# The second mixer in three groups of tokens instead of two, beside an expert gather

**Profiler page.** How to read it: one execution, slowest core, us unless ns; L and a number is a source line. 1 busy time by engine, 2 the same in 40 slices (tenths; PEclk the granted TensorE clock), 3 DMA queues, 4 the chain that set the end, 5 groups by cost and what they waited for, 6 DMA issues and landing times. The chain is left out here.

```text
span 2647.5 us, 25508 instructions
## 1 busy us (share of the span) xinstructions
PE 2159.9 (82%) x7994; PEld 1331.7 (50%) x7994; DVE 1657.7 (63%) x3429; ACT 1017.4 (38%) x2513; POOL 716.2 (27%) x619
## 2 busy tenths in 40 slices
PE   5999978897788697877868786757877877899898
PEld 4778755676333232322224453223333655688777
DVE  5674266536688988878456776747767545455434
ACT  4213346323343333333334344426433535333322
POOL 1020022001344454444434554435443100000000
PEclk8999988998899899898989999889889878899999
DMA  6764200221699999999999999999998522222132
GB/s 210 230 200 114 73 5 25 69 67 74 284 421 421 412 388 421 400 421 402 420 372 421 420 420 417 409 375 378 421 421 354 151 89 81 80 97 98 59 96 96
DMA packets 142971, 682.65 MB, mean 258 GB/s; under 512 B 19920, under 2 KB 36592, under 8 KB 74368
## 3 DMA queue, kind: packets, MB, share of 16 engines
q0 software_dynamic: 73728, 536.90, 49.2%
q1 hardware_dynamic: 69120, 144.27, 16.8%
HBM read 678.98 MB, written 2.10 MB: 257 GB/s over the span
## 5 line engine op out<-in xcount | busy, mean ns | idle before, releaser
L2093 PE MATMUL peer_Y<-peer_w,peer_diag 128*128 128x512 f32 x1792 | 904.3, 643 | 249.1 <-ACT peer_diag L2079 222.0
L2038 POOL DMA_INDIRECT peer_w<-in_peer_uv,peer_eidx x512 | 606.0, 1184 | 753.9 <-PE peer_Y L2093 465.4
L2047 DVE CUSTOM_DVE_ANT_0 peer_w<-peer_w,peer_xtok 128x1024 f32<-128x1024 f32 x512 | 620.3, 1222 | 209.7 <-DMA peer_w<-in_peer_uv,peer_eidx 206.4
L2093 PEld LDWEIGHTS peer_Y<-peer_w,peer_diag 128*128 128x128 f32 x1792 | 338.5, 202 | 763.4 <-ACT peer_diag L2079 458.5
L2071 ACT ACTIVATE peer_gel<-peer_dots 128x1 f32<-128x1 f32 x512 | 103.8, 203 | 722.8 <-DVE peer_dots L2047 720.5
L2079 ACT ACTIVATE peer_diag<-all_ident,peer_a 128x128 f32<-128x128 f32 x448 | 179.9, 402 | 17.1 <-PE peer_Y L2093 2.5
L2073 ACT ACTIVATE peer_a<-peer_gel,peer_gates 128x1 f32<-128x1 f32 x512 | 150.8, 295 | 16.7
L2583 PE MATMUL ffn_acc<-m2f_hs,ffn_cut 128*128 128x512 f32 x352 | 138.1, 392 | 9.4 <-DVE ffn_cut L2631 9.4
L2584 PE MATMUL ffn_acc<-m2f_hs,ffn_cut 128*128 128x512 f32 x352 | 137.9, 392 | 0.0
L2585 PE MATMUL ffn_acc<-m2f_hs,ffn_cut 128*128 128x512 f32 x352 | 137.7, 391 | 0.0
L951 ACT ACTIVATE p_cut<-m1h_raw 128x512 fp32r<-128x512 f32 (+2 forms) x96 | 58.1, 607 | 204.7 <-PE p_acc L898 120.2
(11 more groups left out here) (478 smaller groups left out, 3691.6 us busy)
## 6 DMA issues: line engine op xcount, KB each, us to landing
m_gates<-in_w_ada SPq DMA_DIRECT2D x48, 512.0 KB, 4.2
m2f_raw<-in_w_up SPq DMA_DIRECT2D x22, 1024.0 KB, 4.8
m1h_raw<-in_w_in SPq DMA_DIRECT2D x80, 256.0 KB, 3.0
m20h_raw<-in_w_in SPq DMA_DIRECT2D x48, 256.0 KB, 7.1
m22h_raw<-in_w_in SPq DMA_DIRECT2D x48, 256.0 KB, 2.8
m_down_ring<-in_w_down SPq DMA_DIRECT2D x22, 512.0 KB, 3.5
peer_w<-in_peer_uv,peer_eidx POOLq DMA_INDIRECT x512
m_out_ring<-in_w_out SPq DMA_DIRECT2D x16, 512.0 KB, 5.6
```

What stands on the lines that cost most here:

```text
L2038: pool.indirect_dma_start(self.w[:, n % self.RW].rearrange("p c n -> p (c n)"), None, self.uv_dram, bass.IndirectOffsetOnAxis(self.col(sel ...
L2047: dve.tensor_tensor_reduce(u, u, self.xtok[:, n // PICKS, :], 1.0, 0.0, ALU.mult, ALU.add, self.col(self.dots, n)).then_inc(self.dotted, 1)
L2093: ins = pe.matmul(self.Y[:, h, :], self.diag[:, i % self.RD, :], self.w[:, n % self.RW, 1, h * BANK:(h + 1) * BANK], start=(k == 0), stop= ...
```

**Old kernel.**

| | before |
|---|---|
| time, median of 3 | 2649.41 us (2647.06 to 2650.38) |
| profiled execution: its time, its span | 2649.24 us, 2647.5 us |
| PE busy | 2159.9 us (82%) |
| DVE busy | 1657.7 us (63%) |
| ACT busy | 1017.4 us (38%) |
| POOL busy | 716.2 us (27%) |
| gather DMA (q0) | 536.90 MB |
| other DMA (q1) | 144.27 MB |
| mean granted TensorE clock | 0.922 |

**Computes.**

```python
# PEER: each token picks 128 experts (8 heads x top 16) out of 16384
act = gelu(einsum('td,tkd->tk', xt, peer_u[it]))          # it: the picked experts' numbers
y = einsum('tk,tkd->td', gt * act, peer_v[it])
# second block, mixer: x is the sum after PEER
h = rms_norm(x, norm1_g) * (1 + sc1) + sh1
gq, gk, gv, gr, glr, aq, ak, av = split(h @ w_in)         # 1024 x 3088
y_gla = gla_group(...)        # causal recurrence over chunks of 64 tokens, state per head
y_att = dilated_attention_group(rms_norm(aq), rms_norm(ak), av)   # causal, 8 heads of 64
x = x + g1 * (concat(y_gla, y_att) @ w_out)               # 1024 x 1024
# then norm, w_up (1024 x 5632), causal convolution, gated, w_down (2816 x 1024)
```

**Patch.** The hosted part of the mixer is done in two groups instead of one: tokens 0 to 255 beside steps 259 to 386 (third tile), then tokens 256 to 383 beside steps 387 to 514 (fourth tile); tokens 384 to 511 run alone after the gather. The numbers of gather steps per stage are now shares of the steps of the group. Between groups there is a barrier over all engines, and semaphores are freed. The bank of the decays takes its width from the number of tokens.

```diff
--- before.py
+++ after.py
@@ -550,7 +550,7 @@
             act.activation(self.e3[:], self.dm[:], ACT.Exp, scale=-1.0 / GLA_TAU).then_inc(self.powers, 1)
         elif u == self.PRODUCTS + 9:
             act.wait_ge(self.turned, 1)
-            act.activation(self.klT[:], bank.rearrange("p (t e) -> p t e", e=2 * P), ACT.Copy).then_inc(self.copied, 1)
+            act.activation(self.klT[:], bank[:, 0:2 * self.TOK].rearrange("p (t e) -> p t e", e=2 * P), ACT.Copy).then_inc(self.copied, 1)
 
     def vector(self, dve, u):
         i = u - self.LOGITS
@@ -2196,10 +2196,13 @@
 class Pacer:
 
 
-    def __init__(self, gather, first):
-        self.gather, self.next = gather, first
-
-    def take(self, count, units):
+    SHARES = {"norm": 0.055, "project": 0.345, "gla": 0.2, "attention": 0.21, "out": 0.18}
+
+    def __init__(self, gather, first, last):
+        self.gather, self.next, self.last, self.whole = gather, first, last, last - first
+
+    def take(self, stage, units):
+        count = round(self.whole * self.SHARES[stage]) if stage != "out" or self.last == self.gather.STEPS else self.last - self.next
         count = min(count, self.gather.STEPS - self.next)
         self.next += count
         return Side(self.gather, self.next - count, count, units)
@@ -2207,7 +2210,7 @@
 
 def peer_and_front(nc, consts, resid, mod, d, kept):
 
-    HALF = (0, 1)
+    HOSTED = ((0, 1), (2,))
     STANDALONE = 2 * PICKS + 3
     with Phase(nc, "peer") as ph:
         xtok = ph.sb("xtok", [P, NT, D])
@@ -2229,9 +2232,16 @@
             Phase.gathering = True
             gather = Gather(ph, consts, xtok, resid, d["peer_uv"], Y, eidx, gates, picked)
             pick(nc, gather, top, qT, tables["keys"], mod, kept.rows, STANDALONE)
-        pacer = Pacer(gather, STANDALONE)
-        second_front(nc, consts, resid, mod, d, kept, HALF, xtok[:, 0:2, :], qT[:].rearrange("p h q -> p (h q)"), pacer)
-        finish_gather(nc, gather, pacer.next)
+        done = STANDALONE
+        for group in HOSTED:
+            n, tail = len(group), (group[-1] + 2) * PICKS + 3
+            pacer = Pacer(gather, done, min(gather.STEPS, tail))
+            second_front(nc, consts, resid, mod, d, kept, group, xtok[:, 0:n, :], qT[:].rearrange("p h q -> p (h q)")[:, 0:2 * n * D], pacer)
+            done = pacer.next
+            gather.fetch_to(nc.gpsimd, done)
+            nc.multi_engine_barrier(Straight.ALL)
+            Phase.recycle(nc)
+        finish_gather(nc, gather, done)
 
 
 def first_mixer(nc, consts, resid, mod, d):
@@ -2663,7 +2673,7 @@
     seen = (group[-1] + 1) * P
     name = f"m2{group[0]}"
     part = lambda i: mod[:, i * KD:(i + 1) * KD]
-    side = (lambda count, units: pacer.take(count, units)) if pacer is not None else (lambda count, units: ALONE)
+    side = (lambda stage, units: pacer.take(stage, units)) if pacer is not None else (lambda stage, units: ALONE)
     with Phase(nc, name) as ph:
         feature_major = lambda j: inputs[:, j * 4 * TOK:(j + 1) * 4 * TOK].rearrange("p (c q) -> p c q", q=TOK)
         qT, qkT, grT = (feature_major(j) for j in range(3))
@@ -2680,7 +2690,7 @@
                 hs = ph3.sb("hs", [P, 2, KD, TOK], F32R)
                 ring = Early(ph3.sb("raw", [P, 6 if pacer is not None else KD, BANK]), project_loads([(d["w_in_2"][:, 3 * 512 + GLA_RANK:4 * 512 + GLA_RANK], None)]))
                 norm_transpose(nc, name + "n", consts, resid, hs, d["norm1_g"], mod=(part(1), part(0)), tokens=group, early=[ring, head_gains] + ([gla_tables] if made is not None else []),
-                               keep=space, side=side(14, n))
+                               keep=space, side=side("norm", n))
                 tok = lambda dst: ("tok", [(P, i * P, dst(i)) for i in range(n)])
                 feat = lambda fn, dst: ("feat", fn, [dst[:, j, :] for j in range(4)])
                 c_att = 3 * 512 + GLA_RANK
@@ -2691,18 +2701,18 @@
                 order = att + rest + low if pacer is not None else att + low + rest
                 jobs = [(d["w_in_2"][:, c:c + width], o) for c, width, o in order]
                 with Phase(nc, name + "i") as ph4:
-                    beside = side(85, len(jobs) * KD)
+                    beside = side("project", len(jobs) * KD)
                     guest = HeadNorm(ph4, consts, aq, ak, (head_gains["g_q"], head_gains["g_k"]), qT, kept.kT[:, :, cols], n, beside)
                     if made is not None:
                         guest = Two(guest, made)
                     project(nc, name + "p", hs, jobs, ring, [gla_tables] if made is None else [], guest, tokens=TOK, side=beside)
-            gla(nc, name + "l", consts, qkT, gv, lowT, grT, gla_tables, mixT, kept.state, group, [], side(50, 7 + n), made)
+            gla(nc, name + "l", consts, qkT, gv, lowT, grT, gla_tables, mixT, kept.state, group, [], side("gla", 7 + n), made)
         dilated = Tables(ph, table=([P, DIL_H, seen], d["c_dilated"][:, :, SEQ - seen:]))
         out_ring = Early(ph.sb("out_ring", [P, 2, D]), out_loads(d["w_out_2"]))
         at = lambda x: lambda h: x[64 * (h % 2):64 * (h % 2) + 64, h // 2, :]
         attention(nc, name + "a", consts, at(qT), at(kept.kT), kept.av, None, dilated, 0, DIL_E ** -0.5, mixT[:, 4:8, :], [out_ring],
-                  tiles=group, slots=2 if pacer is not None else 4, side=side(52, DIL_H * n // 2 + 1))
-        out_project(nc, name + "o", mixT, d["w_out_2"], KD, resid, out_ring, gate=kept.rows[:, 0, :], tiles=group, side=side(45, 2 * KD - 2))
+                  tiles=group, slots=2 if pacer is not None else 4, side=side("attention", DIL_H * n // 2 + 1))
+        out_project(nc, name + "o", mixT, d["w_out_2"], KD, resid, out_ring, gate=kept.rows[:, 0, :], tiles=group, side=side("out", 2 * KD - 2))
 
 
 def second_ffn(nc, consts, resid, mod, d, kept, out):
@@ -2745,7 +2755,7 @@
                 kept = Kept(ph2)
                 peer_and_front(nc, consts, resid, mod, d, kept)
                 with Phase(nc, "late") as ph3:
-                    second_front(nc, consts, resid, mod, d, kept, (2, 3), ph3.sb("space", [P, 2, D])[:], ph3.sb("inputs", [P, 4 * D])[:])
+                    second_front(nc, consts, resid, mod, d, kept, (3,), ph3.sb("space", [P, 1, D])[:], ph3.sb("inputs", [P, 2 * D])[:])
                 second_ffn(nc, consts, resid, mod, d, kept, out)
         if stop < 4:
             with Phase(nc, "dump") as ph2:
```

**Estimate beforehand.** The prediction took the hosted stage to be bound by DMA, with the lone mixer paced largely by weight loads and splits. It summed 2649 - 49 (lone mixer) + 44 (third weight pass) + 18 (dips, barriers) = 2662 us, range 2632 to 2692.

**After the run.** The kernel now needs 3.6% more time.

The changed kernel takes 2742.22 us (median of 4, 2740.65 to 2751.86) where the kernel before took 2648.23 us beside it: 1.036 times as long, 95% interval 1.0346 to 1.0379, or 94 us more. The profiled execution has a span of 2738.9 us against 2647.5 us.

What follows compares the result with a forecast made beforehand.

Steps and rivals of the forecast that it cites:

- the lone mixer at the end: Mixer of tokens 256 to 511, running alone: loses one tile, 195 us to an estimated 146 us, 49 us saved.
- the third reading of the weights: Hosted stage: a third pass over the weights, with an attention table some 18.4 MB at 0.42 MB per us, 44 us.
- run the mixer more densely beside the gather: Hosted stage: a mixer of two tiles has 128 gather steps to hide behind instead of 256; 15 us for more dips.
- it would not halve: Lone mixer: weight splits on DVE (0.69 us a unit) and weight loads stay whatever the tokens; estimate 146 us of 195.
- on averages it fits: Two tiles beside 128 gather steps: DMA takes about 360 us and PE's two loads some 275 us.
- more dips: Hosted stage: more dips like the one at 1750 us, as PE is already 88% busy in its projection; 15 us.
- barriers: Barriers that the change brings: 3 us added.
- the engine near its limit: PE in the hosted projection: already 88% busy, so more dips should come; its two loads some 275 us.

**Why the prediction was wrong.**

The prediction had three parts: what the lone mixer at the end saves, what the third reading of the weights costs, and what it costs to run the mixer more densely beside the gather. The hosted stage is the stretch in which a mixer and the expert gather run together; a gather step fetches, for each of 128 tokens, the rows of one expert that it picked, and uses them; a weight unit is one loaded block of `w_in`, which ACT and DVE split into a high and a low part; the packed group is the mixer of tokens 0 to 255 beside the 128 steps of the third tile.

**The lone mixer at the end** was put at 146 us after a fall of 49 us. It took 142.4 us, a fall of 49.6 us, stage by stage near the estimate: norm 12, projection 58 (estimate 62), recurrence 16, attention 27, output 29 us. (Its length before, taken as 195 us, was 192.1 by the same marks: both ends were some 3 us high, so that the difference met so well is partly luck.) That it would not halve was right, and the reason given fits: the weights' loads and splits do not shrink with the tokens.

**The step that failed** was the cost of hosting: "on averages it fits", with 15 us for more dips, 3 us for barriers and 44 us for the bytes of the third reading, 62 us in all. The hosted stage grew by 145.1 us. The direction, slower, came out, but the time, 2742 us, lies 50 us above the end of the range.

**The main cause** is that a full pass of the mixer was put beside every 128 gather steps, where before one pass had 256 steps, and that a pass has a time of its own beside the gather that depends little on its tokens: 447.8 us with two tiles, 393.0 with one. With the same two tiles hosted as before, but in two passes of one tile (408.7 and 388.5 us) and with the one more reading of the weights that this brings, the hosted stage took 797.2 us against 695.7, and the kernel 103 us more than before. With two tiles packed beside 128 steps, the last 128 steps bare and the weights read as often as before, the kernel took 52 us more. The averages (PE busy 75%, DVE 63% in the packed group) show none of it, since no engine is full and each waits for another.

**The mechanism** was shown for the projections, which hold half of the growth (73.6 of 145.1 us). ACT's program had the gather's gelu ahead of the next weight split, and DVE's the low half of a unit ahead of the unit's dot product, so the two engines took turns, 2.96 to 3.99 us a round in the trace, with one gather step in most rounds. Before, a unit had about 1.5 steps (85 steps over 56 units); a second step in a unit cost only 1.14 us, and the rounds just kept up with the DMA at 419 GB/s. With 44 steps over 56 units they did not, and the rate fell to 356 GB/s. With ACT's part of the gather issued behind the next split the changed kernel fell from 2742.22 to 2709.05 us, and its two projections from 306.2 to 269.8 us; the same move left the kernel before as it was (2648.25 against 2648.45 us). So of the 73.6 us the turns cost 36.4. The other 37.2 us stay at the DMA's full rate (408 and 403 GB/s in the two projections, shares 1.01 and 1.00), and an estimate from the bytes gives as much: 12.6 MB of `w_in` and three more steps (88 instead of 85) of 1.05 MB at 421 GB/s are 37 us.

**The bytes** were priced at 44 us as if the stage would stay bound by DMA, and added to the other costs. With some 19 MB of the weights' traffic taken away from the changed kernel it took 2742.44 us, the same: there the rounds of ACT and DVE are longer than the DMA's work and hide it. Only the slower of the two is paid at a time. The bytes bind again once the turns are broken: then ACT waits 29.4 us for weights in the packed projection.

**PE** was named as the engine near its limit, and its two loads beside 128 steps were put at some 275 us. It was busy for 334.6 us in the packed group, and yet with two of three projection products left out in the hosted groups the kernel took 2742.46 us, so this work of PE set nothing.

**The barriers** were put at 3 us. At the new boundary between the two hosted groups POOL issued no gather step from 1782.6 to 1800.5 us, and the DMA fell to 92 and 47 GB/s (1790 to 1795 and 1795 to 1800 us), where it had moved 421 GB/s just before. How much of the kernel's time this cost was not isolated.

**What is left** is argued from the trace and was not isolated. Outside the projections the hosted stage grew by 71.5 us: norms 12.9, from the projection to the attention's first load 24.1, attention 30.6, output 3.9. There are stretches in which the gather stands still because an engine that it needs waits for something of the mixer. Windows of 10 us of the changed kernel (length, busy PE, PEld, DVE, ACT, POOL, clock, DMA share, GB/s), and two instructions of its timeline:

```profile
1600.00:1610.00 10.00, 7.83 (x26) 3.70 (x26) 3.04 (x9) 1.64 (x10) 3.43 (x3) 0.64 0.13 27
...
1640.00:1650.00 10.00, 4.68 (x8) 2.01 (x8) 5.59 (x13) 6.09 (x15) 2.63 (x2) 0.59 0.39 126
2060.00:2070.00 10.00, 7.66 (x12) 3.28 (x12) 6.98 (x12) 6.67 (x17) 3.96 (x3) 0.60 0.39 135
```

```profile
1606.07 1.04 POOL L2362 TENSOR_TENSOR m20l_rstd<-m20l_ms,all_half 128x4 f32<-128x4 f32 x1 [10.71 <-DVE m20l_ms L2457]
...
1641.77 0.29 DVE L1186 CUSTOM_DVE_ANT_0 m20a_s<-m20a_S,m_table 128x128 f32<-128x128 f32 x1 [11.49 <-DMA m_table<-in_c_dilated]
```

The first window is the recurrence of the packed group: POOL, which issues the gather, stands 10.71 us in front of an instruction of the recurrence, and only then issues the next step. The other two are the starts of attention in both groups, where DVE waits for the attention table, 11.5 and 13.5 us (before once, 13.3 us), takes no dot product meanwhile, and POOL waits 16.6 and 19.2 us for the slots. The gather runs at 27, 126 and 135 GB/s in these windows. A pass brings such stretches each time, so two hosted passes bring them twice. The Trainium skill, page "Perfetto Trace Analysis", section "Roofline", says that with matmul and HBM utilization both low a kernel is bound by latency. These windows agree for DMA; for PE they leave it open, since its busy time (7.83, 4.68 and 7.66 of 10 us) does not say how near its peak it ran.

**What to carry to other kernels.**

Before a guest's work is packed beside a stream, ask how many steps of the stream each round of the guest's loop still carries, and write out that round over the engines in program order. If its length per step exceeds the DMA's time for the step and what is loaded beside it, the DMA stops being the bottleneck, whatever the busy shares say. A pass with costs that do not depend on its tokens (weight splits, table loads, starts of stages) becomes little cheaper with fewer tokens: moving one tile from the end into a hosted pass of its own, with the other two tiles packed beside half as many steps, saved 50 us at the end and cost 145 us beside the gather. Where two in-order engines hand work to each other, issuing one side's dependent part one unit later can break the turns with no other change (33 us of the 94 here, nothing in the kernel before).

**What the runs showed of the hardware.**

A DMA share of 0.94 did not mean that DMA was the limit: in the packed projection it stood beside 356 GB/s, and with the weights' loads cut to an eighth it was 0.82 at 292 GB/s and the time the same. Nor did a share of 1.02 at 419 GB/s by itself show up as waits for data: in the projection of the kernel before DVE waited for the gather's rows for 5.9 us, and for 63.7 us at the same rate once ACT's part was moved.

Halving the moving columns of the products in feature layout from 256 to 128 barely changed them: their recorded length is 283 ns in the lone mixer before and 275 ns after, and in an unbroken row they start every 0.12 and every 0.11 us (64 products at each place in the program). So these products hardly shrank with the tokens either. The weight loads beside them stayed at about 190 ns.
